# A grouped mixture of experts: result rows go back to their tokens by weighted one-hots on TensorE instead of through memory

## The chip, the cores and the metric

The kernel runs on one core of one Trainium2 chip. The metric is the device time of one execution in microseconds (us). All data are fp32.

## What is computed

One layer of a decoder trunk for 336 tokens (64 of a sample group, 16 learned ones, 256 of a prompt), each with 1024 channels. A retention branch and a convolution branch are merged, projected, added to the input and normalised; this gives x1. Then comes the part that the change touches, a mixture of 16 SwiGLU experts. A router picks for every token one group of four experts and in it the two best ones, with weights w that add up to 1. Cut to what matters:

```
gates[token, e] = w of e if e is one of the token's two experts, else 0
y = 0
for e in 16 experts:
    he = silu(x1 @ w_gate[e]) * (x1 @ w_up[e])
    y  = y + gates[:, e] * (he @ w_down[e])
out = layernorm(2**0.25 * x1 + y)
```

Each of the three weights of an expert is 1024 x 1024, 4 MB, so the experts' weights are 192 MB. The output y and the retention and convolution states are returned.

## The kernel before

The first half computes the two branches and x1 (token tiles of 112, three of them: `TT`, `NT`). Then the router's result is used to gather: for every expert the tokens that chose it are packed into slots, 64 (`LOW`) for most experts. The experts 2 to 15 are sorted by their count of tokens; those that stand at the positions 6 and 10 of the order of work (`WIDE_AT`) get the seats of the fullest ones, with 96 slots (`CAP`). If some expert has more tokens than its slots, a dense branch for all tokens and all experts runs instead (`dense_path`).

The gathered branch is written out by hand, one expert after the other, in the order of TensorE's program (`gathered_path`). The engines meet by counters: `group_done` counts TensorE's groups in a fixed order of names (`expert_groups`, `GAT`), and each of the eight PSUM banks has a counter of evacuations. A group `g{e}.{q}` is a quarter of the gate projection of expert e (256 of the 1024 input rows), `u` is up, `d` is down, `o` and `e` the same for the slots 64 to 95 of a wide expert. One quarter uses one weight block of 1 MB. `main` (line 900) does it as four matmuls: 64 slots are the stationary side, 512 weight columns move, and the two column halves n go to the lower and the upper 64 PSUM partitions. The profile has two records for each fp32 matmul, so a block has eight. For expert e TensorE runs: g.0, the transposes of the hidden rows of expert e - 1 (`h_turn`), u.0, the four down blocks of e - 1, g.1, u.1, the gather of expert e + 1 (`tokens`, group s: x1 times a 0/1 matrix `pk`, line 1257), g.2, u.2, the transposes of the gathered rows (`tokens_turn`, group x, line 880), g.3, u.3. VectorE (DVE) builds `pk` (`pick`, lines 1958 to 1962), copies x, and multiplies silu(gate) by up (`hidden`, line 1969). ScalarE (ACT) copies s, h and the results d and applies silu.

The weight blocks are loaded by the sync queue (line 596) into 19 slots in the order of their use; block i + 19 is issued when TensorE has read block i. Loads run ahead while x1 is still being computed.

The result rows of an expert: ACT copies them from bank 3 to one of two tiles `yo` (line 1489), GpSimd (POOL) stores them to a buffer `y_slots` in device memory (line 810; line 817 for the wide slots) and frees the tile when the store has landed. While the last expert runs, POOL fetches for every token its two rows by indirect DMA (line 825) into weight slots that have become free (`y_back`), and DVE adds them to 2**0.25 * x1 with their weights (line 2019). The last expert goes another way: a one-hot matrix with the weights (`picks_back`, built at line 1998) is turned by TensorE (`back`), the running sum is put into six banks by a matmul with the identity in the middle of the last down projection (`carried`, line 979), and `back` times the result rows is added there (line 1011: contraction over 64 slots, 112 tokens by 512 channels, the two halves on the lower and the upper 64 rows of the array). The closing layernorm reads the six banks.

Of the kernel before, what the change touches and what calls it, by code (L numbers as in the profile page):

```python
# [6 lines left out]
D = 1024  # L7
# [7 lines left out]
T = NS + NP  # L15
TT = 112
NT = T // TT
# [6 lines left out]
FIXED, WIDE_AT = 2, (6, 10)  # L24
# [159 lines left out]
def program(nc, x_prompt, x_sample, state_ret, state_conv, meta_tokens, w_in, b_in, w_ret_o, conv_w, conv_b,  # L184
# [10 lines left out]
    with ctx:  # L195
# [125 lines left out]
        yo = [at("yo0", tail_of_x, [128, 512]), at("yo1", tail_of_slot, [128, 512])]  # L321
# [3 lines left out]
        last_w = sb("last_w", [TT, 2, NT])  # L325
        last_q = sb("last_q", [TT, 2, NT])
        early_slot = sb("early_slot", [TT, 2, NT], mybir.dt.int32)
        early_w = sb("early_w", [TT, 2, NT])
        early_f = sb("early_f", [TT, 2, NT])
# [20 lines left out]
        most_i = sb("most_i", [TT, 1], mybir.dt.int32)  # L350

        base[0] = start["tab"] + 4 * TB["cos"][0]
        wide_t = sb("wide_t", [128, 512])
        picks_back = sb("picks_back", [TT, NT, 2, LOW])
        assert base[0] <= start["tab"] + 4 * TB["mean"][0]
        pk = at("pk", start["vec"], [TT, NT, CAP])
        back = at("back", start["csum"], [128, T])
# [52 lines left out]

        def expert_groups(e):
# [10 lines left out]
            names = g + ([f"7h{e - 1}"] + u + [f"7k{e - 1}"] * wide(e - 1) + o + down(e - 1) if e else u + o)  # L422
            for q in range(1, 4):
                names += sum(pair(q), [])
# [4 lines left out]
                if q == 1 and e == NE - 3:  # L429
                    names += ["2back"]  # L430
# [30 lines left out]
        y_back = [at(f"y_back{t}", slot_at[(BACK_AT + t) % NSLOT], [TT, 2, D]) for t in range(NT)]  # L461
# [19 lines left out]
        order_ready, y_begun, sg_wide, e_moved = (sem(n) for n in ("order_ready", "y_begun", "sg_wide", "e_moved"))  # L481
# [24 lines left out]
        gathered = [sem(f"gathered{t}") for t in range(NT)]  # L506
        picks_ready, back_ready, early_ready, summed = (sem(n) for n in ("picks_ready", "back_ready", "early_ready", "summed"))
# [3 lines left out]
        yo_stored, yo_free = sem("yo_stored"), sem("yo_free")  # L511
# [179 lines left out]
        def _(pool):  # L691
# [105 lines left out]
            with pool.If(pool.value_load(most_i[0:1, 0:1], min_val=0, max_val=T + CAP) <= CAP):  # L797

                pool.sem_inc(yo_free, 2)

                def rows_of(slots, at_, c0, c1):
                    return slots[FIRST_ROW[SEAT[at_]] + c0:FIRST_ROW[SEAT[at_]] + c1, :]

                stored = 0
                for e in range(NE - 1):
                    pool.wait_ge(*took(GAT, f"d{e}.3"))
                    alone(pool, waits_met)
                    to = rows_of(y_slots, e, 0, LOW)
                    for n in range(2):
                        pool.dma_start(to[:, 512 * n:512 * n + 512], yo[e % 2][LOW * n:LOW * n + LOW, :]).then_inc(yo_stored, 16)  # L810
                        stored += 16
                    if wide(e):
                        pool.wait_ge(*took(GAT, f"e{e}.3"))
                        alone(pool, waits_met)
                        to = rows_of(y_slots, e, LOW, CAP)
                        for n in range(2):
                            pool.dma_start(to[:, 512 * n:512 * n + 512], wide_t[32 * n:32 * n + 32, :]).then_inc(yo_stored, 16)
                            stored += 16
                    pool.wait_ge(yo_stored, stored)
                    pool.sem_inc(yo_free, 1)  # L820
                pool.wait_ge(early_ready, 1)
                pool.wait_ge(group_done, max(read_last(BACK_AT + t) for t in range(NT)))
# [4 lines left out]
                for t in range(NT):  # L827
                    pool.wait_ge(gathered[t], 32)

                last_bias(1, ln2_late)  # L830
# [4 lines left out]
        def _(pe):  # L835
# [47 lines left out]
            def gathered_path():  # L883
# [87 lines left out]

                def carried():

                    for t in range(NT):
                        for n in range(2):
                            room(FIN, f"f{t}{n}", 0)
                        pe.wait_ge(summed, t + 1)
                        for n in range(2):
                            pe.matmul(bank[FIN.bank[f"f{t}{n}"]][0:TT, :], ident[0:TT, 0:TT], y[:, t, 512 * n:512 * n + 512], start=True, stop=False)

                for e in range(NE):
# [4 lines left out]
                    for q in range(4):  # L986
                        main(f"g{e}.{q}", q, x)
                        if q == 0 and e:
                            h_turn(e - 1)
                        main(f"u{e}.{q}", q, x)  # L990
# [10 lines left out]
                        if q == 1 and e == NE - 3:  # L1001
                            pe.wait_ge(back_ready, NT)
                            turn(GAT, "back", 0, [(bank[2][:, t * TT:(t + 1) * TT], picks_back[:, t, :, :].rearrange("p n c -> p (n c)"), TT) for t in range(NT)])
                h_turn(NE - 1)
                down(NE - 1, carried)
                evacuated("back")
                evacuated(f"d{NE - 1}.3")
                for t in range(NT):
                    for n in range(2):
                        half = slice(LOW * n, LOW * n + LOW)  # L1010
                        pe.matmul(bank[FIN.bank[f"f{t}{n}"]][0:TT, :], back[half, t * TT:(t + 1) * TT], yo[(NE - 1) % 2][half, :],
# [280 lines left out]
        def _(act):  # L1292
# [181 lines left out]
            with act.If(act.value_load(most_i[0:1, 0:1], min_val=0, max_val=T + CAP) <= CAP):  # L1474
# [11 lines left out]
                def result(e):  # L1486
                    act.wait_ge(yo_free, e + 1)
                    b, ev = full(GAT, f"d{e}.3")
                    act.activation(yo[e % 2][:, :], b[:, :], ACT.Copy).then_inc(ev, 1)  # L1489
                    if wide(e):  # L1490
                        b, ev = full(GAT, f"e{e}.3")
                        if e != WIDE_AT[0]:
                            act.wait_ge(yo_free, WIDE_AT[WIDE_AT.index(e) - 1] + 3)
                        act.activation(wide_t[0:64, :], b[64:128, :], ACT.Copy).then_inc(e_moved, 1)

# [7 lines left out]
                for e in range(NE):  # L1503
# [5 lines left out]
                    if e == NE - 3:  # L1509
                        b, ev = full(GAT, "back")  # L1510
                        act.activation(back[:, :], b[:, 0:T], ACT.Copy).then_inc(ev, 1)
                    swish(e)
                hidden_turned(NE - 1)
# [37 lines left out]
        def _(dve):  # L1551
# [388 lines left out]
            with dve.If(most_now <= CAP):  # L1940
# [11 lines left out]
                def pick(e):  # L1952

                    n = CAP if wide(e) else LOW
                    if e > 1:
                        last = f"r{e - 1}" if wide(e - 1) else f"s{e - 1}"
# [7 lines left out]
                    dve.sem_inc(picks_ready, 1)  # L1964
# [19 lines left out]
                def apart():  # L1984

                    for k in range(2):
                        f, w = gs[:, 1 + k, :], gs[:, 3 + 2 * k, :]
                        start = float(FIRST_ROW[NE - 1])
                        link(dve.scalar_tensor_tensor(last_w[:, k, :], f, start, w, ALU.is_ge, ALU.mult))
                        link(dve.scalar_tensor_tensor(last_q[:, k, :], f, start, f, ALU.is_ge, ALU.mult))  # L1990
                        link(dve.tensor_tensor(early_w[:, k, :], w, last_w[:, k, :], ALU.subtract))
                        link(dve.tensor_tensor(early_f[:, k, :], f, last_q[:, k, :], ALU.subtract))
                    dve.tensor_copy(early_slot[:, :, :], early_f[:, :, :]).then_inc(early_ready, 1)
                    link(dve.tensor_tensor(last_w[:, 0, :], last_w[:, 0, :], last_w[:, 1, :], ALU.add))
                    link(dve.tensor_tensor(last_q[:, 0, :], last_q[:, 0, :], last_q[:, 1, :], ALU.add))
                    link(dve.tensor_scalar(last_q[:, 0, :], last_q[:, 0, :], float(FIRST_ROW[NE - 1]), None, ALU.subtract))
                    for t in range(NT):
                        dve.tensor_scalar(picks_back[:, t, :, :], row[:, 0:LOW].unsqueeze(1).to_broadcast([TT, 2, LOW]), last_q[:, 0, t:t + 1],
                                          last_w[:, 0, t:t + 1], ALU.is_equal, ALU.mult).then_inc(back_ready, 1)

                pick(1)
                for e in range(NE):
                    if e and wide(e - 1):
                        wide_turned(e - 1)
                        wide_result(e - 1)
                    if e < NE - 1:
                        tokens(e + 1)
                    if e < NE - 2:
# [4 lines left out]
                    if e == NE - 2:  # L2013
                        dve.tensor_scalar(y[:, :, :], x1[:, :, :], ALPHA, None, ALU.mult).then_inc(y_begun, 1)
                dve.wait_ge(y_begun, 1)
                for t in range(NT):
                    dve.wait_ge(gathered[t], 32)
# [123 lines left out]
```

## Time and profile before

| | us |
|---|---|
| median of 3 runs | 1071.37 |
| lowest and highest run | 1070.22, 1072.72 |
| the profiled execution, its own time | 1072.63 |
| its span, first to last instruction | 1070.8 |
| TensorE busy in the span | 996.7 |
| VectorE busy | 516.2 |
| ScalarE busy | 261.4 |
| GpSimd busy | 105.3 |

The span is 1.83 us shorter than the execution's own time. The mean granted TensorE clock over the span is 0.989 of 2.4 GHz. Busy time of TensorE is modelled at the ends of its records and says nothing of the use of the array. In the rows below, a timeline row joins neighbouring records of one kind: start, time from the first start to the last end (the last record's end lies some 0.16 us after the next could start), engine, line, operation, count, and in brackets the idle time before it and who ended it.

### The profile page before, as it was taken

How to read it: one execution, taken by the hardware profiler on the slowest of the kernel's cores; microseconds unless marked ns; L12 is line 12 of the kernel's file. 1: busy time of each engine (PE TensorE's matmuls, PEld its weight loads, DVE VectorE, ACT ScalarE, POOL GpSimd, SP SyncE). 2: the span in 40 equal slices, each digit the busy share in tenths (PEclk: the TensorE clock that was granted, in tenths of full speed). 3: DMA queues.
4: the chain of work that ended last, by engine and by line, in shares of the span. 5: the costliest groups of instructions: out<-in, count | busy, mean ns of one | idle time of the engine just before them, and what ended most of it. 6: DMA issues, size and time to landing. Idle time of an engine off the chain costs nothing.

```text
span 1070.8 us, 13752 instructions
## 1 busy us (share of the span) xinstructions
PE 996.7 (93%) x5384; PEld 612.3 (57%) x5384; DVE 516.2 (48%) x879; ACT 261.4 (24%) x341; POOL 105.3 (10%) x203
## 2 busy tenths in 40 slices
PE   3999999999999999999999999999998999888763
PEld 3986898599869877999875333333332323222211
DVE  4498889898978997765674111110101111000024
ACT  3433243224423341465322010100100001000002
POOL 3020211023001300400000000000000000000020
PEclk9999999999999999999999999999999999999978
DMA  9672585287529743976589999999999999999992
GB/s 221 192 248 91 211 272 200 79 270 270 182 79 303 267 137 131 278 250 236 184 328 393 408 410 410 409 410 410 409 410 410 409 409 410 409 410 410 409 307 77
DMA packets 117892, 314.72 MB, mean 294 GB/s; under 512 B 8170, under 2 KB 45466, under 8 KB 117808
## 3 DMA queue, kind: packets, MB, share of 16 engines
q1 hardware_dynamic: 101600, 263.95, 66.0%
q0 software_dynamic: 15952, 49.37, 14.0%
q8 instruction: 45, 0.74, 0.3%
q10 hardware_dynamic: 272, 0.47, 0.2%
q14 instruction: 23, 0.19, 0.0%
HBM read 288.98 MB, written 25.49 MB: 294 GB/s over the span
## 4 chain that ended last, share of the span: by engine, by line
PE 59%; DMA 14%; SPq 13%; DVE 11%; issue 2%; ACT 1%; DVEq 0%; ACTq 0%
PE bank L839 36%; PE bank L900 15%; SPq L596 12%; DMA wslot<-in_w_down_dram 6%; DMA wslot<-in_w_gate_dram 5%; DVE lo L1289 3%; DVE cT L1607 2%; PE bank L880 2%; PE bank L1257 2%; DMA raw<-in_w_in_dram 1%; DMA x_in<-in_x_prompt_dram 1%; PE bank L1145 1%; DVE st L1751 1%; ACT hi L1284 1%; PE bank L907 1%
## 5 line engine op out<-in xcount | busy, mean ns | idle before, releaser
L900 PE MATMUL bank<-wslot,xg 128*64 128x512 f32 x1024 | 236.0, 598 | 15.7 <-DMA wslot<-in_w_up_dram 7.9
L839 PE MATMUL bank<-xT_hi,hi 128*128 128x336 f32 x512 | 165.1, 322 | 3.0 <-DVE lo L1289 1.6
L839 PE MATMUL bank<-xT_hi,lo 128*128 128x336 f32 x512 | 163.1, 319 | 0.0
L839 PE MATMUL bank<-xT_lo,hi 128*128 128x336 f32 x512 | 162.9, 318 | 0.0
L1943 DVE COPY xg<-bank 128x512 f32<-128x512 f32 (+1 forms) x17 | 11.0, 659 | 310.7 <-PE bank L880 310.7
L900 PEld LDWEIGHTS bank<-wslot,xg 128*64 128x64 f32 x1024 | 68.6, 136 | 156.8 <-issue 125.6
L1289 DVE TENSOR_TENSOR lo<-raw,hi 128x2048 fp32r<-128x2048 f32 x56 | 128.3, 2290 | 61.1 <-ACT hi L1284 36.9
L1284 ACT ACTIVATE hi<-raw 128x2048 fp32r<-128x2048 f32 x47 | 90.0, 1914 | 197.3 <-PE bank L839 177.2
L900 PE MATMUL bank<-wslot,hT 128*64 128x512 f32 x512 | 120.0, 611 | 16.2 <-DMA wslot<-in_w_down_dram 16.2
L1607 DVE SCALAR_TENSOR_TENSOR cT<-W,vec,cT 128x336 f32<-128x336 f32 x240 | 118.6, 563 | 0.0
L839 PEld LDWEIGHTS bank<-xT_hi,hi 128*128 128x128 f32 x512 | 98.0, 191 | 4.1 <-DVE lo L1289 2.2
L839 PEld LDWEIGHTS bank<-xT_lo,hi 128*128 128x128 f32 x512 | 98.1, 192 | 0.1
L839 PEld LDWEIGHTS bank<-xT_hi,lo 128*128 128x128 f32 x512 | 97.9, 191 | 0.0
L900 PEld LDWEIGHTS bank<-wslot,hT 128*64 128x64 f32 x512 | 35.5, 139 | 96.0 <-issue 71.2
L810 POOL DMA_DIRECT2D y_slots<-yo x30 | 15.9, 534 | 434.9 <-ACT yo L1489 434.7
L839 PE MATMUL bank<-hi,xT_lo 128*112 128x512 f32 x144 | 56.4, 392 | 0.0
L1489 ACT ACTIVATE yo<-bank 128x512 f32<-128x512 f32 x16 | 9.6, 597 | 168.7 <-PE bank L900 168.7
L1751 DVE SCALAR_TENSOR_TENSOR st<-st,tab,bank 128x512 f32<-128x512 f32 x64 | 43.5, 743 | 4.1 <-PE bank L1145 4.1
L839 PE MATMUL bank<-sg_hi,hi 128*128 128x336 f32 x128 | 43.0, 336 | 0.0
L1257 PE MATMUL bank<-x,pk 112*64 112x512 f32 x180 | 41.3, 593 | 0.0
L839 PE MATMUL bank<-sg_lo,hi 128*128 128x336 f32 x128 | 40.5, 317 | 0.0
L839 PE MATMUL bank<-sg_hi,lo 128*128 128x336 f32 x128 | 40.5, 316 | 0.0
(287 smaller groups left out, 1156.5 us busy)
## 6 DMA issues: line engine op xcount, KB each, us to landing
wslot<-in_w_gate_dram SPq DMA_DIRECT2D x64, 1024.0 KB, 18.4
wslot<-in_w_up_dram SPq DMA_DIRECT2D x64, 1024.0 KB, 18.8
wslot<-in_w_down_dram SPq DMA_DIRECT2D x64, 1024.0 KB, 18.7
raw<-in_w_in_dram SPq DMA_DIRECT2D x40, 1024.0 KB, 6.3
st<-in_state_ret_dram POOLq DMA_DIRECT2D x32, 512.0 KB, 4.9
out_dram<-st POOLq DMA_DIRECT2D x32, 512.0 KB, 4.5
raw<-in_w_ret_o_dram SPq DMA_DIRECT2D x8, 1024.0 KB, 5.7
raw<-in_w_conv_o_dram SPq DMA_DIRECT2D x4, 1024.0 KB, 5.9
```

What stands on the lines that cost most here:

```text
L596: sp.dma_start(wslot[i % NSLOT][:, :].rearrange("p (i n) -> p i n", i=2), src).then_inc(w_full[i % NSLOT], 16)
L810: pool.dma_start(to[:, 512 * n:512 * n + 512], yo[e % 2][LOW * n:LOW * n + LOW, :]).then_inc(yo_stored, 16)
L839: i = pe.matmul(out, a, b, start=s, stop=e)
L880: i = pe.transpose(out, in_, ident[0:n, 0:n])
L900: last = pe.matmul(out[LOW * n:LOW * n + LOW, :], x[:, 2 * q + i, 0:LOW], w[:, i, n, :], start=q == 0 and i == 0, stop=q == 3 and i == 1)
L907: last = pe.matmul(out[32 * s:32 * s + 32, :], x, w, start=first, stop=end)
L1257: last = pe.matmul(bank[5][LOW * n:LOW * n + LOW, :], p[:, t, 0:LOW], x1[:, t, 512 * n:512 * n + 512], start=t == 0, stop=t == NT - 1)
L1284: act.activation(dst[:, hslot, :], src[:, slot, :], ACT.Copy).then_inc(ready, 1)
L1289: dve.tensor_tensor(l[:, u % RH, :], src[:, u % R, :], h[:, u % RH, :].bitcast(f32), ALU.subtract).then_inc(lready, 1)
L1607: ins = dve.scalar_tensor_tensor(out, src, tap, out, ALU.mult, ALU.add)
L1751: dve.scalar_tensor_tensor(st[:, s, p, :], st[:, s, p, :], hs[:, HGAM:HGAM + 1], b[:, :], ALU.mult, ALU.add).then_inc(e, 1)
L1943: return dve.tensor_copy(to.rearrange("p (n k) c -> p n k c", n=2), b.rearrange("p (k n c) -> p n k c", k=4, n=2))
```

## The change

Every expert's result rows now go the way that only the last expert's went. `yo` is one tile, there are no stores, no gathers and no `y_slots` rows. For expert e DVE builds `gains`, the 0/1 matrix `pk` of that expert times each token's weight for it (`weigh`; `pick` moves behind `hidden`). TensorE turns it (`back_turn`, three transposes into bank 7, before u.3 of the expert ahead), ACT copies it to `back`. While expert e + 1 runs, TensorE multiplies `back` by the result rows for the three token tiles, two matmuls each (`returned_rows`: after s, after x and after g.3), into the banks 3 and 4, and DVE adds both halves to `y_sum` (`gather_in`), which begins as 2**0.25 * x1. The carried matmul of the last expert reads `y_sum`. One expert has 96 slots instead of two; its slots 64 to 95 have a turn and matmuls of their own. The buffer for the software DMA descriptors is set to 2048 bytes per partition.

```diff
-FIXED, WIDE_AT = 2, (6, 10)
+FIXED, WIDE_AT = 2, (6,)
...
-                for e in range(NE - 1):
-                    pool.wait_ge(*took(GAT, f"d{e}.3"))
...
-                        pool.dma_start(to[:, 512 * n:512 * n + 512], yo[e % 2][LOW * n:LOW * n + LOW, :]).then_inc(yo_stored, 16)
...
-                for t in range(NT):
-                    for k in range(2):
-                        pool.indirect_dma_start(y_back[t][:, k, :], None, y_slots[0:FIRST_ROW[NE - 1], :], bass.IndirectOffsetOnAxis(early_slot[:, k, t:t + 1], 0)
-                                                ).then_inc(gathered[t], 16)
...
+                def back_turn(e):
+
+                    pe.wait_ge(gains_ready, e + 1)
+                    turn(GAT, f"b{e}", 0, [(bank[7][:, t * TT:(t + 1) * TT], gains[:, t, :, :].rearrange("p n c -> p (n c)"), TT) for t in range(NT)])
+                    if wide(e):
+                        turn(GAT, f"c{e}", 0, [(bank[6][0:64, t * TT:(t + 1) * TT], gains_wide[:, t, :, :].rearrange("p n c -> p (n c)"), TT) for t in range(NT)])
+
+                def returned_rows(e, t):
+
+                    if t == 0:
+                        evacuated(f"b{e}")
+                        evacuated(f"d{e}.3")
+                        if wide(e):
+                            evacuated(f"c{e}")
+                            evacuated(f"e{e}.3")
+                    for n in range(2):
+                        room(GAT, f"y{e}.{t}{n}", 0)
+                    for n in range(2):
+                        half = slice(LOW * n, LOW * n + LOW)
+                        i = pe.matmul(bank[3 + n][0:TT, :], back[e % 2][half, t * TT:(t + 1) * TT], yo[half, :], start=True, stop=not wide(e))
+                        if not wide(e):
+                            i.then_inc(group_done, 1)
+                    if wide(e):
+                        for n in range(2):
+                            half = slice(32 * n, 32 * n + 32)
+                            pe.matmul(bank[3 + n][0:TT, :], back_wide[half, t * TT:(t + 1) * TT], wide_t[half, :], start=False, stop=True).then_inc(group_done, 1)
...
                         main(f"g{e}.{q}", q, x)
                         if q == 0 and e:
                             h_turn(e - 1)
+                        if q == 3 and e:
+                            returned_rows(e - 1, 2)
+                        if q == 3 and e < NE - 1:
+                            back_turn(e + 1)
                         main(f"u{e}.{q}", q, x)
...
+                        if q == 0 and e == 0:
+                            back_turn(0)
+                        if q in (1, 2) and e:
+                            returned_rows(e - 1, q - 1)
...
+                def back_turned(e):
+                    b, ev = full(GAT, f"b{e}")
+                    act.activation(back[e % 2][:, :], b[:, 0:T], ACT.Copy).then_inc(ev, 1)
...
+                def weigh(e):
+
+                    if e == 1:
+                        dve.wait_ge(group_done, GAT.done("b0"))
+                    n = CAP if wide(e) else LOW
+                    link(dve.scalar_tensor_tensor(held[:, :, :], from_first[:, :, :], -0.5, gs[:, 3:6:2, :], ALU.is_gt, ALU.mult))
+                    link(dve.scalar_tensor_tensor(held[:, :, :], from_first[:, :, :], n - 0.5, held[:, :, :], ALU.is_lt, ALU.mult))
+                    link(dve.tensor_tensor(gain_of[:, :], held[:, 0, :], held[:, 1, :], ALU.add))
+                    for t in range(NT):
+                        i = dve.tensor_scalar(gains[:, t, :, :], pk[:, t, 0:LOW].unsqueeze(1).to_broadcast([TT, 2, LOW]), gain_of[:, t:t + 1], None, ALU.mult)
...
+                def gather_in(e, t):
+
+                    for n in range(2):
+                        b, ev = full(GAT, f"y{e}.{t}{n}")
+                        c = slice(512 * n, 512 * n + 512)
+                        dve.tensor_tensor(y_sum[:, t, c], b[0:TT, :], y_sum[:, t, c], ALU.add).then_inc(ev, 1)
...
+                pick(0)
+                weigh(0)
                 pick(1)
+                link(dve.tensor_scalar(y_sum[:, :, :], x1[:, :, :], ALPHA, None, ALU.mult))
+                weigh(1)
                 for e in range(NE):
                     if e and wide(e - 1):
                         wide_turned(e - 1)
                         wide_result(e - 1)
+                    if e:
+                        gather_in(e - 1, 0)
                     if e < NE - 1:
                         tokens(e + 1)
+                    if e:
+                        gather_in(e - 1, 1)
+                        gather_in(e - 1, 2)
+                    hidden(e)
                     if e < NE - 2:
                         pick(e + 2)
-                    if e == 5:
-                        apart()
-                    hidden(e)
+                        weigh(e + 2)
...
-    nc = _bacc.Bacc("TRN2", target_bir_lowering=False, num_devices=1)
+    nc = _bacc.Bacc("TRN2", target_bir_lowering=False, num_devices=1, dynamic_dma_scratch_size=2048)
```

## Rows read from the trace of the kernel before

**Rows 1.** Busy us by stretch: PE, PEld, DVE, ACT, POOL, clock, DMA share, GB/s

```profile
577.10:757.00 179.90, 179.35 (x872) 59.68 (x874) 22.55 (x71) 18.60 (x30) 6.37 (x12) 1.00 1.02 407
757.00:1038.00 281.00, 248.92 (x1183) 76.20 (x1181) 29.80 (x63) 23.61 (x40) 17.17 (x28) 0.99 1.03 404
...
1008.00:1044.00 36.00, 23.00 (x78) 6.21 (x75) 7.96 (x7) 1.79 (x3) 6.71 (x8) 0.81 1.02 334
```

**Rows 2.** Who waited for the weight loads of line 596: us, times

```profile
  PE bank L900: 31.1, 38
```

**Rows 3.** Timeline of PE, an ordinary expert without waits

```profile
590.10 0.66 PE L880 MATMUL bank<-tab,mid 128*128 128x128 f32 x4
...
595.99 0.66 PE L880 MATMUL bank<-tab,mid 128*128 128x128 f32 x4
596.57 1.94 PE L900 MATMUL bank<-wslot,xg 128*64 128x512 f32 x8
598.34 7.04 PE L900 MATMUL bank<-wslot,hT 128*64 128x512 f32 x32
605.21 3.60 PE L900 MATMUL bank<-wslot,xg 128*64 128x512 f32 x16
...
621.23 1.94 PE L900 MATMUL bank<-wslot,xg 128*64 128x512 f32 x8
```

**Rows 4.** DMA issues of the result rows: count, KB each, median us to landing

```profile
y_slots<-yo POOLq DMA_DIRECT2D x30, 128.0 KB, 5.4
...
y_back<-y_slots,early_slot POOLq DMA_INDIRECT x6, 13.1
```

**Rows 5.** Timeline of PE, the last blocks

```profile
1024.67 1.94 PE L900 MATMUL bank<-wslot,xg 128*64 128x512 f32 x8 [2.28 <-DMA wslot<-in_w_up_dram]
...
1031.38 3.68 PE L900 MATMUL bank<-wslot,hT 128*64 128x512 f32 x8 [3.27 <-DMA wslot<-in_w_down_dram]
1037.92 3.68 PE L900 MATMUL bank<-wslot,hT 128*64 128x512 f32 x8 [2.85 <-DMA wslot<-in_w_down_dram]
1041.53 6.33 PE L979 MATMUL bank<-x,tab 112*112 112x512 f32 x12
```

**Rows 6.** Timelines of PE and ACT around the first wide expert

```profile
695.18 1.94 PE L900 MATMUL bank<-wslot,xg 128*64 128x512 f32 x8
...
712.75 0.59 ACT L1480 ACTIVATE wide_t<-bank 64x512 f32<-64x512 f32 x1 [2.10 <-PE bank L950]
...
723.11 0.63 PE L880 MATMUL bank<-tab,mid 128*128 128x128 f32 x4 [0.55 <-DVE mid L1969]
...
737.84 1.92 PE L907 MATMUL bank<-wslot,xg 128*32 128x512 f32 x16
739.70 2.80 PE L1257 MATMUL bank<-x,pk 112*64 112x512 f32 x12
...
756.19 1.94 PE L900 MATMUL bank<-wslot,xg 128*64 128x512 f32 x8
```

**Rows 7.** Timeline of PE and its weight loads, the last expert's way back

```profile
1052.30 2.83 PE L1011 MATMUL bank<-yo,back 64*112 64x512 f32 x12 [0.85 <-ACT yo L1489]
1052.79 0.21 PEld L1011 LDWEIGHTS bank<-yo,back 64*112 64x112 f32 x2 [0.22 <-issue]
1053.22 0.21 PEld L1011 LDWEIGHTS bank<-yo,back 64*112 64x112 f32 x2 [0.22 <-issue]
```

**Rows 8.** The tile picks_back: durations ns min/median/max, first and last start

```profile
L880 PE MATMUL bank<-tab,picks_back x3: 259/259/315, 954.0 to 954.3; 112*128 112x112 f32 x3
```

**Rows 9.** Timeline of DVE, a pick, the last expert's one-hots, a product from a bank

```profile
578.28 0.17 DVE L1958 TENSOR_SCALAR from_first<-gs 112x6 f32<-112x6 f32 x1 [1.39 <-issue]
...
578.88 0.68 DVE L1962 SCALAR_TENSOR_TENSOR pk<-row,from_first,pk 112x64 f32<-112x64 f32 x3
...
594.39 0.69 DVE L1969 TENSOR_TENSOR mid<-bank,mid 128x512 f32<-128x512 f32 x1 [1.72 <-PE bank L900]
...
721.51 0.86 DVE L1998 TENSOR_SCALAR picks_back<-row,last_q,last_w 112x128 f32<-112x128 f32 x3
```

More of the change, by code:

```diff
@@ L409, in wide, with returned @@
             return e in WIDE_AT
+        def returned(e, t):
+            return [f"3y{e}.{t}0", f"4y{e}.{t}1"]
         def expert_groups(e):
@@ L421, in expert_groups @@
             g, u, o = pair(0)
-            names = g + ([f"7h{e - 1}"] + u + [f"7k{e - 1}"] * wide(e - 1) + o + down(e - 1) if e else u + o)
+            names = g + ([f"7h{e - 1}"] + u + [f"7k{e - 1}"] * wide(e - 1) + o + down(e - 1) if e else u + o + ["7b0"])
             for q in range(1, 4):
-                names += sum(pair(q), [])
+                g, u, o = pair(q)
+                names += g
+                if q == 3:
+                    names += returned(e - 1, 2) * (e > 0)
+                    if e < NE - 1:
+                        names += [f"7b{e + 1}"] + [f"6c{e + 1}"] * wide(e + 1)
+                names += u + o
                 if q == 1 and e < NE - 1:
@@ L428, in expert_groups @@
                     names += [f"6x{e + 1}"] + [f"2v{e + 1}"] * wide(e + 1)
-                if q == 1 and e == NE - 3:
-                    names += ["2back"]
+                if q < 3 and e:
+                    names += returned(e - 1, q - 1)
             return names + ([f"7h{e}"] + down(e) if e == NE - 1 else [])
@@ L480, in program @@
         w_full = [sem(f"w_full{i}") for i in range(NSLOT)]
[L481 removed]
+        order_ready, sg_wide, e_moved = (sem(n) for n in ("order_ready", "sg_wide", "e_moved"))
         mhi_ready, mlo_ready = sem("mhi_ready"), sem("mlo_ready")
@@ L505, in program @@
         most_ready = sem("most_ready")
-        gathered = [sem(f"gathered{t}") for t in range(NT)]
-        picks_ready, back_ready, early_ready, summed = (sem(n) for n in ("picks_ready", "back_ready", "early_ready", "summed"))
+        picks_ready, gains_ready = (sem(n) for n in ("picks_ready", "gains_ready"))
         y1_ready = sem("y1_ready")
@@ L1000, in gathered_path @@
                             tokens_turn(e + 1)
-                        if q == 1 and e == NE - 3:
-                            pe.wait_ge(back_ready, NT)
-                            turn(GAT, "back", 0, [(bank[2][:, t * TT:(t + 1) * TT], picks_back[:, t, :, :].rearrange("p n c -> p (n c)"), TT) for t in range(NT)])
+                        if q == 0 and e == 0:
+                            back_turn(0)
+                        if q in (1, 2) and e:
+                            returned_rows(e - 1, q - 1)
                 h_turn(NE - 1)
                 down(NE - 1, carried)
-                evacuated("back")
+                evacuated(f"b{NE - 1}")
                 evacuated(f"d{NE - 1}.3")
@@ L1010, in gathered_path @@
                         half = slice(LOW * n, LOW * n + LOW)
-                        pe.matmul(bank[FIN.bank[f"f{t}{n}"]][0:TT, :], back[half, t * TT:(t + 1) * TT], yo[(NE - 1) % 2][half, :],
+                        pe.matmul(bank[FIN.bank[f"f{t}{n}"]][0:TT, :], back[(NE - 1) % 2][half, t * TT:(t + 1) * TT], yo[half, :],
                                   start=False, stop=True).then_inc(group_done, 1)
@@ L1508, in _ @@
                         tokens(e + 1)
-                    if e == NE - 3:
-                        b, ev = full(GAT, "back")
-                        act.activation(back[:, :], b[:, 0:T], ACT.Copy).then_inc(ev, 1)
+                    if e == 0:
+                        back_turned(0)
                     swish(e)
+                    if e < NE - 1:
+                        back_turned(e + 1)
                 hidden_turned(NE - 1)
@@ L1955, in pick @@
                     if e > 1:
-                        last = f"r{e - 1}" if wide(e - 1) else f"s{e - 1}"
+                        last = f"c{e - 1}" if wide(e - 1) else f"b{e - 1}"
                         dve.wait_ge(group_done, GAT.done(last))
```

88 lines of the change are left out of this document (24 added, 64 removed).

## The prediction

> **What bounds the kernel now.** I read the page's slices first (DMA full over the whole second half, PE nearly so), then the busy time by stretch, the waits of TensorE (PE), and last TensorE's own timeline. The expert part begins at 577.07 us and runs in two regimes [rows 1]. From 577 to 757 us PE is busy for 179.35 of 179.90 us: it has a stock of weights and works at its own pace. From 757 to 1038 us it is busy for 248.92 of 281 us, and in both stretches the DMA share is full at 404 to 407 GB/s. PE waited 38 times, 31.1 us in all, for weight blocks [rows 2]. So the DMA stream sets the end now, and PE has slack, but only as much as those waits and what hangs on them. The change takes bytes off the DMA stream and puts matmuls on PE. The question is therefore whether PE's added work is more than its slack.
>
> PE's own pace is read where nothing waits [rows 3]. A block of weights (1 MB) is 8 records, two side by side; 32 records take 605.21 - 598.34 = 6.87 us, so two take 0.43 us and a block 1.72 us. One expert is 621.23 - 596.57 = 24.66 us. The DMA needs 1.049 MB / 0.407 = 2.58 us for a block, 30.9 us for an expert. PE's stock shrinks to nothing by 757 us, as the stretches show.
>
> **What goes.** (a) DMA traffic: 30 stores of 128 KB, 3.93 MB, and six gathers, each 112 rows of 4 KB, 2.75 MB [rows 4]. Together 6.7 MB, at 407 GB/s 16.4 us of the stream. Their issues on POOL and the waits behind them go too; POOL has nothing else there. The last weight block that PE waited for (at 1037.92 [rows 5]) could so be there at 1021.5.
>
> (b) If PE sets the end, it gets back everything that it lost to the stream:
> - the waits, 31.1 us, and the breaks themselves: a block that stands alone takes 1.94 from its first start to its last end [rows 5], in a row of blocks 1.72, so each wait costs 0.22 beyond what is counted as idle: 38 x 0.22 = 8.4 us;
> - the second wide expert. Its sibling lies in the stretch without DMA waits: 756.19 - 695.18 = 61.01 us for two experts against 2 x 24.66, so 11.7 [rows 6], of which 0.55 is a wait for DVE. Its down projection adds two units of four strips (1.86 each by 739.70 - 737.84, and 0.15 for the change of tile shape) and one turn of 0.5: 4.5. Without the wait 15.6 us;
> - that wait of 0.55, because the list of scalar operations that held DVE up (the function apart) is gone;
> - the slow clock. The last blocks take 3.68 instead of 1.94, and the carried matmuls 6.33 for 12 records instead of 5.3 [rows 5]; the stretch 1008 to 1044 was granted 0.81 on average, that is a part of it at 1.2 instead of 2.4 GHz, after PE had stood idle for blocks [rows 1]. A PE that doesn't wait keeps 2.4 GHz: 2 x 1.74 + 1.0 = 4.5 us.
> Sum 60.2. One cover is lost: before the last down projection ACT copies the turned hidden rows, now inside the DMA wait of 3.27 us; this costs some 0.85 (as the wait on ACT's eviction at 1052.30 [rows 7]). So 59.3 us come back at most.
>
> **What comes.** (c) Per returned expert six matmuls (three token tiles, two column halves), contraction 64 rows, output 112 x 512. The kernel already does exactly this for its last expert: line 1011, 12 records, 2.83 us, the loads of two records each starting 0.43 us apart (1052.79, 1053.22) [rows 7]. So the two halves run side by side and a pair costs 0.86. There the six stand in a row; the change puts each pair alone between units of another shape. The price of a change of shape: 16 four-strip records should take 1.72 and take 1.86 [rows 6], and the four transposes of a turn take 596.57 - 595.99 = 0.58 where four times a quarter of 0.43 is 0.43 [rows 3]; I take 0.15 per change. Pair 1 stands between the gather matmuls and weights: 0.86 + 2 x 0.15 = 1.16. Pair 2 follows the token turn, whose exit was paid anyway: 1.02. Pair 3 is followed by the turn of the one-hots, three transposes that the trace has as well (259 ns each, overlapped, some 0.11 apart as in the other turns) [rows 8]: 0.15 + 0.86 + 0.1 + 0.53 = 1.64. Sum 3.8 us per expert. A gain is excluded, since this is work that PE did not have. Bounds: 2.6 + 0.3 = 2.9 with no price for a change of shape, and 6 x 0.86 + 0.6 + 3 x 0.3 = 6.6 if the halves did not overlap. I take 3.8, since the overlap is measured in the same shape.
>
> (d) 14 experts (1 to 14) pay this: 53.4. Expert 15 pays without the turn: 3.2. Expert 0 has two turns: 1.3. The wide expert's return adds two more matmuls per tile (three times 0.86 + 0.15) and a turn of 0.5: 3.5; and its pair 1 one expert earlier needs bank 4, which ACT empties from 712.75 on, when the wide gather has ended, for 0.59 [rows 6]; PE could have gone on 0.16 earlier: 0.85 with the signal.
>
> (e) At the start DVE now does pick(0), weigh(0), pick(1), the scaling of y_sum and weigh(1) where it did pick(1). A pick is 578.28 to 579.56 = 1.3 us, the small operations of weigh 0.2 each with their links, the three one-hots 0.86 [rows 9]. DVE begins at 578.28, gains_ready falls at 578.28 + 1.3 + 0.6 + 0.9 = 581.1; PE arrives at 577.07 + 2 x 1.72 + 0.1 = 580.6. Wait 0.6. Behind it on PE stands everything; but pick(1) is not needed until 585.
>
> Sum: 53.4 + 3.2 + 1.3 + 4.35 + 0.6 = 62.9 us.
>
> (f) New waits that I cost at nothing. Pair 3 needs pair 2's banks back: DVE adds two halves of 0.69 (the form of hidden [rows 9]) behind the token copy, while PE runs one block. With the token turn at 590.1 [rows 3] as it is now: pair 2 ends at 591.8, the adds at 592.5 and 593.1, and PE is through with the block at 593.5: 0.4 us to spare, thin. If it fails, 0.2 to 1 us per expert, 3 to 15 us. Pair 3's adds end about when the up block does, so the product (hidden) is not late. ACT's additional copy (no more than the 0.59 of [rows 6]) stands behind the silu and before the next hidden turn, two blocks away. On DVE pick and weigh (3.3 us) move behind the product; the next thing that needs DVE comes 10 us later. The smaller store for POOL's descriptors touches only queues before 577 us: from nothing to some 5 us, the median landing of its 128 KB stores [rows 4], once, if one state load came late; I take 0, since these loads are issued one at a time and well ahead.
>
> A rule of the Trainium skill speaks against (c): page "TensorE: Matmul & The Clock Gate", Part 3, says that a weight load overlaps running matmuls only when it goes to another row group. By it the second pass of each half would pay its load. The rows at line 1011 show both passes of a half 0.43 us apart with loads of 0.21 in between [rows 7], so here it doesn't bind; what it would make is priced below.
>
> **The sum.** 62.9 - 59.3 = +3.6 us on the profiled execution's 1072.63, which is 1.26 above the median of 1071.37; against the median 1075.0. In this case PE bounds the whole expert part: it reaches the last-but-two block at about 1051.4 + 3.6 - 3.65 - 5.3 - 1.7 = 1044, the DMA has it from 1021.5, so 22 us are to spare and no weight is waited for. PE frees a slot every 28.5 / 12 = 2.37 us, DMA fills one in 2.58, so the stock shrinks by 0.2 us per block and is not used up. What comes after the last block is as before.
>
> **Rivals.**
> 1. Faster: the changes of shape cost nothing, so 2.9 instead of 3.8 per expert: 14 x 0.9 + 1 gained, -10 us, 1061. For it: line 1011 shows no seam between pairs. Against: each seam in rows 3 and 6 shows 0.1 to 0.15. Half the price gives 1068.
> 2. Slower: pair 3 waits for DVE. From 0.4 us later than worked out in (f) it is on PE's path in every expert; at 0.5 us each 15 x 0.5 = 7.5, at 1 us 15: 1082 to 1090. For it: the spare is thin, and semaphores and branches are estimated. Against: DVE is idle most of the time [rows 1].
> 3. The two halves don't overlap when alone, 6.6 per expert: 15 x 2.8 = 42, 1117. Against: the six of line 1011 begin after a wait of 0.85, and 12 records in 2.83 us leave no room for a first pair that runs one after the other [rows 7].
> 4. Loads exposed: two loads of 0.21 [rows 7] per pair that nothing covers, 45 pairs: 19 us, 1094. Against: the same rows, where they are covered. The rule above would make this.
> 5. DMA stays the bound and its 16 us are won: 1055. It needs PE's whole addition under 59.3 - 16.4 = 43 us, 2.7 per expert, less than the bare matmuls and turn (2.9). Nearly excluded.
> 6. The change doesn't gather at all: with one wide expert the dense branch is taken if a second expert has more than 64 rows. Worked out from the reference's inputs, the fullest experts have 70, 58 and 55 rows, so the gathered branch stays; else gate and up alone are 16 x 16 x 24 = 6144 matmuls of 336 columns, at half of 0.43 us per 512 columns 0.87 ms more.
>
> **Chances.** Forecast (1070 to 1079) 0.54; rival 1 and its half price 0.16; rival 2 0.20; rival 3 0.02; rival 4 0.03; rival 5 0.04; rival 6 0.01. The range 1066 to 1088 takes in the half price of rival 1 and most of rival 2. About 0.2% (2.1 us, 1069.2 to 1073.5) is what a measurement of this kernel can tell from no change. Within it falls a fifth of the forecast's mass and a part of rival 1's, 0.2; faster gets the rest of rival 1, rival 5 and a little of the forecast's lower end, 0.19; slower the remaining 0.61.
>
> **What would show it.** Right: PE's waits for weights after 757 us nearly gone, the period of an ordinary expert 28 to 29 us from the second to the last, PE busy about 0.99 until 1050, granted clock 1.0 throughout, the last weights landed 20 us before their use. Wrong in (c): the records of a pair 0.43 apart in starts instead of in twos, or a gap before the next weights above 0.15. Wrong in (f): PE idle before pair 3 with DVE's add as releaser. Wrong in (e): a wait over 1 us at 581. If waits for weights remain, the bound is not PE and the forecast falls to rival 5's side.

## The result and the profile after

| | before | after |
|---|---|---|
| median, us | 1071.02 (6 runs) | 1078.91 (6 runs) |
| lowest to highest, us | 1070.22 to 1072.72 | 1077.56 to 1082.58 |
| profiled execution, us | 1072.63 | 1078.35 |
| its span, us | 1070.8 | 1076.5 |
| expert part: first weight matmul to the last expert's return, us | 475.23 | 478.35 |

By the medians the kernel became 7.9 us slower; the ratio is 1.008, 95% interval 1.0065 to 1.0095 (7.0 to 10.2 us). The forecast was 3.6 us slower, range 1066 to 1088. So the sign and the range held, and 1078.91 lies at the very edge of the forecast's own band (1070 to 1079); the size was off by 4.3 us. The table shows at once where to look. In the two profiled executions, which differ by 5.7 us, the expert part, about which the whole prediction argues, grew by 3.12 us (577.07 to 1052.30 before; 579.55 to 1057.90 after). Nearly all of the rest, 2.48 us, lies ahead of it. The first weight matmuls before (the return at 1052.30 stands in [rows 7]):

```profile
577.07 7.09 PE L900 MATMUL bank<-wslot,xg 128*64 128x512 f32 x32 [0.69 <-ACT xg L1471]
```

and the first weight matmuls and the last expert's return after:

```profile
579.55 3.65 PE L877 MATMUL bank<-wslot,xg 128*64 128x512 f32 x16 [0.69 <-ACT xg L1480]
...
1057.90 2.83 PE L1020 MATMUL bank<-yo,back_odd 64*112 64x512 f32 x12 [0.79 <-ACT yo L1497]
```

One thing told ahead of the prediction is to be corrected: the weight blocks go through 21 slots, not 19. No term of the sum rests on it.

First the same stretches as in [rows 1], of the kernel after: length, then busy time of PE, PEld, DVE, ACT and POOL (records), granted clock, DMA share, GB/s.

```profile
577.10:757.00 179.90, 178.07 (x834) 59.12 (x834) 50.82 (x146) 20.07 (x35) 0.00 (x0) 1.00 1.02 403
757.00:1038.00 281.00, 281.00 (x1325) 90.08 (x1323) 69.10 (x166) 27.34 (x48) 0.00 (x0) 1.00 0.99 392
1008.00:1044.00 36.00, 34.97 (x159) 11.00 (x155) 8.82 (x14) 2.95 (x6) 0.00 (x0) 1.00 0.64 230
1038.00:1057.00 19.00, 17.43 (x68) 5.60 (x64) 2.86 (x5) 1.19 (x2) 0.00 (x0) 1.00 0.00 0
```

From 757 to 1038 us PE is busy for all of the 281 us, where [rows 1] has 248.92. The bound has changed hands, from the DMA stream to PE. The clock near the end is 1.00 (2.4 GHz) where it was 0.81. The DMA is busy for 0.64 of 1008 to 1044 and not at all from 1038: the stream ends some 20 us before PE needs its last blocks (at 1053.46). VectorE's busy time has more than doubled; the waits show what that costs, 0.4 us once.

The waits of PE in the whole execution (line, releaser, us in total, times, longest):

```profile
PE bank L857 <- DMA x_in<-in_x_prompt_dram: 13.6, 2, 13.0
PE bank L1066 <- DMA v2rows<-in_b_in_dram: 3.5, 1, 3.5
...
PE bank L968 <- ACT wide_t L1489: 0.8, 1, 0.8
...
PE bank L857 <- DVEq L1996: 0.4, 1, 0.4
```

No row names a weight slot: the 31.1 us of [rows 2] are gone. The wait for the wide expert's rows (0.8) and that for the first weighted one-hots (0.4) are the prediction's 0.85 and 0.6. But the second row is new. PE waited 3.5 us for `v2rows`, a small load near the start, which nothing in the expert part touches.

An ordinary expert on PE after, beside [rows 3] (line 968 is the return, line 857 a turn, line 1266 the gather):

```profile
600.63 1.94 PE L877 MATMUL bank<-wslot,xg 128*64 128x512 f32 x8
...
609.26 3.60 PE L877 MATMUL bank<-wslot,xg 128*64 128x512 f32 x16
612.70 2.75 PE L1266 MATMUL bank<-x,pk 112*64 112x512 f32 x12
615.37 1.11 PE L968 MATMUL bank<-yo,back_even 64*112 64x512 f32 x4
616.42 3.65 PE L877 MATMUL bank<-wslot,xg 128*64 128x512 f32 x16
620.00 0.66 PE L857 MATMUL bank<-tab,mid 128*128 128x128 f32 x4
...
623.50 1.11 PE L968 MATMUL bank<-yo,back_even 64*112 64x512 f32 x4
624.55 0.51 PE L857 MATMUL bank<-tab,gains 112*128 112x112 f32 x3
624.99 3.65 PE L877 MATMUL bank<-wslot,xg 128*64 128x512 f32 x16
...
629.16 1.94 PE L877 MATMUL bank<-wslot,xg 128*64 128x512 f32 x8
```

No row of this stretch has a bracket, so nothing waits. The period is 629.16 - 600.63 = 28.53 us; the prediction has 24.66 + 3.8 = 28.46. Each pair holds PE for 1.04 or 1.05 (615.37 to 616.42), and the weights behind it take 3.58 to the next start instead of the 3.44 that 16 records take in a row (609.26 to 612.70). The four weight loads of a pair are through 0.28 us after its start, and no other load falls into it:

```profile
615.37 0.28 PEld L968 LDWEIGHTS bank<-yo,back_even 64*112 64x112 f32 x4 [0.81 <-issue]
```

Now the start. POOL in the first 31 us, before:

```profile
3.92 3.00 POOL L694 DMA_DIRECT2D vrows<-in_conv_w_dram  x2
...
7.46 0.54 POOL L694 DMA_DIRECT2D v2rows<-in_b_in_dram  x1
```

and after, where the buffer for POOL's descriptors has 2048 bytes:

```profile
12.04 1.52 POOL L702 DMA_DIRECT2D vrows<-in_conv_w_dram  x1 [8.19 <-issue]
21.53 1.51 POOL L702 DMA_DIRECT2D vrows<-in_conv_w_dram  x1 [7.97 <-issue]
...
29.93 0.56 POOL L702 DMA_DIRECT2D v2rows<-in_b_in_dram  x1 [6.34 <-issue]
```

The same loads, in the same order; but POOL stands still three times, 8.19 + 7.97 + 6.34 = 22.5 us, and issues `v2rows` at 29.93 instead of 7.46. The load itself is quicker there, 2.5 us from issue to landing against 13.2 before, so it lands 11.8 us later, not 22.5: at 32.4 instead of 20.7. Before, PE used it at 31.39, 10.7 us after it had landed; now PE has need of it at about 28.9, before it is even issued:

```profile
28.61 0.32 PE L816 MATMUL bank<-xT_hi,lo 128*128 128x336 f32 x1
32.44 0.47 PE L1066 MATMUL bank<-tab,vrows 72*128 72x72 f32 x4 [3.51 <-DMA v2rows<-in_b_in_dram]
...
33.88 0.48 PE L816 MATMUL bank<-xT_lo,hi 128*128 128x336 f32 x1
34.16 0.48 PE L816 MATMUL bank<-xT_hi,lo 128*128 128x336 f32 x1
```

And the granted clock in a stretch ahead of the wait and in one behind it (the columns of [rows 1]):

```profile
24.00:29.00 5.00, 4.93 (x32) 4.65 (x31) 0.00 (x0) 0.00 (x0) 0.00 (x0) 1.00 0.71 208
33.40:36.40 3.00, 3.00 (x12) 2.97 (x11) 0.00 (x0) 2.83 (x8) 0.64 (x2) 0.50 0.70 184
```

Behind the 3.51 us PE ran at 0.50, the 1.2 GHz level, for about ten records: these start 0.28 us apart (33.88, 34.16 and so on) instead of the 0.155 of the stretch ahead (32 starts in 5 us), another 1.3 us. The stall cost about 4.8 us in this execution. The difference of the two profiled executions shows less ahead of the experts (579.55 - 577.07 = 2.5), since PE's wait for the input x took 13.6 us here and 15.6 in the one before.

### The profile page after: what moved, and what is told of

It reads as the page before. It is cut to its first block, busy times and chain, and to the rows that moved or that the text cites. A ratio compares the mean times of both kernels' runs of the same rounds, so it can differ in the third digit from the quotient of the medians.

```text
span 1076.5 us, 14176 instructions
## 1 busy us (share of the span) xinstructions
PE 1030.9 (96%) x5508; PEld 626.6 (58%) x5508; DVE 582.0 (54%) x1048; ACT 266.4 (25%) x354; POOL 81.9 (8%) x163
## 4 chain that ended last, share of the span: by engine, by line
PE 82%; DVE 11%; issue 3%; DMA 2%; ACT 1%; POOL 1%; DVEq 0%; POOLq 0%; ACTq 0%; SPq 0%
PE bank L816 35%; PE bank L877 31%; PE bank L968 4%; PE bank L1266 4%; PE bank L857 4%; DVE lo L1298 3%; DVE cT L1621 2%; DMA raw<-in_w_in_dram 1%; PE bank L884 1%; PE bank L1154 1%; DVE st L1765 1%; ACT hi L1293 1%; DVE o_tok L1727 1%; POOL vrows L702 1%; PE bank L983 0%
## 5 line engine op out<-in xcount | busy, mean ns | idle before, releaser
L2003 DVE TENSOR_TENSOR y_sum<-bank,y_sum 112x512 f32<-112x512 f32 x90 | 58.0, 686 | 254.9 <-PE bank L968 244.0
L877 PE MATMUL bank<-wslot,hT 128*64 128x512 f32 x512 | 113.2, 593 | 0.7 <-ACT hT L1493 0.7
L803 POOL TENSOR_TENSOR x<-x,ln_late 112x1024 f32<-112x1024 f32 x1 | 2.3, 2335 | 506.8 <-DVE x L2061 506.8
```

The costliest lines, as they stand in the source:

```text
L877: last = pe.matmul(out[LOW * n:LOW * n + LOW, :], x[:, 2 * q + i, 0:LOW], w[:, i, n, :], start=q == 0 and i == 0, stop=q == 3 and i == 1)
L2003: dve.tensor_tensor(y_sum[:, t, c], b[0:TT, :], y_sum[:, t, c], ALU.add).then_inc(ev, 1)
```

## The experiments

The theory behind the first four runs (S and D in the expectations): D, the expert part went as predicted, PE taking over as the bound; S, what is missing comes from the small descriptor buffer, at the start. The rivals are told in each expectation. The kernel before ran beside all of them, 1071.81 us by the median of 29 runs for the first four and 1072.28 of 9 for the last two.

### The small buffer alone

The kernel before, with one argument of the change:

```diff
-    nc = _bacc.Bacc("TRN2", target_bir_lowering=False, num_devices=1)
+    nc = _bacc.Bacc("TRN2", target_bir_lowering=False, num_devices=1, dynamic_dma_scratch_size=2048)
```

> The kernel before, with only the buffer for POOL's DMA descriptors cut to 2048 bytes per partition. Theory S (the small buffer costs at the start): in the profile after, POOL stands still three times before 30 us (8.2, 8.0, 6.3 us), the last bias rows land late and PE waits 3.5 us for them at 32 us and then runs 10 records at half the clock; so this kernel is 4 to 5 us slower than the one before, 1075 to 1076. Rival P (the whole excess of the change lies in the expert part): no difference, 1071.

Measured: 1075.66 us, ratio 1.003 (1.0016 to 1.0043), so 1.7 to 4.6 us, 3.2 in the middle, somewhat less than the 4 to 5 expected. Its profile has the wait of the kernel after (waits of PE):

```profile
PE bank L1057 <- DMA v2rows<-in_b_in_dram: 4.7, 1, 4.7
```

and POOL's stops stand in its timeline:

```profile
12.77 1.52 POOL L694 DMA_DIRECT2D vrows<-in_conv_w_dram  x1 [8.85 <-issue]
23.45 1.51 POOL L694 DMA_DIRECT2D vrows<-in_conv_w_dram  x1 [9.15 <-issue]
...
32.22 0.55 POOL L694 DMA_DIRECT2D v2rows<-in_b_in_dram  x1 [6.71 <-issue]
```

The buffer alone makes the wait and a loss that can be measured. Its runs spread from 1070.84 to 1078.28: the fastest show nearly no loss. That fits a load that comes late by a few us or just in time, but only one execution was profiled, and that one is among the slower (1077.24 us; its experts begin at 580.81).

### The change without the small buffer

The kernel after with the full descriptor buffer. The room comes from two of the 21 weight slots, which now hold `y_sum` and a tile `back`:

```diff
-                   + [raw_at + 8192 * i for i in range(6)] + [m_at, cT_at + 16384, cT_at + 24576, ln_at, x1T_at])
+                   + [raw_at + 8192 * i for i in range(6)] + [m_at, ln_at, x1T_at])
...
-        y_sum = sb("y_sum", [TT, NT, D])
-        back_odd = sb("back_odd", [128, T])
+        y_sum = at("y_sum", cT_at + 16384, [TT, NT, D])
+        back_odd = at("back_odd", cT_at + 16384 + 4 * NT * D, [128, T])
...
-    nc = _bacc.Bacc("TRN2", target_bir_lowering=False, num_devices=1, dynamic_dma_scratch_size=2048)
+    nc = _bacc.Bacc("TRN2", target_bir_lowering=False, num_devices=1)
```

> The changed kernel with the descriptor buffer back at its former size; the room comes from two of the 21 weight slots, in which y_sum and one tile of the turned one-hots now lie. Theory S: the 4 to 5 us of the start come back and what is left is PE's sum, +3.1 to 3.6 us on the kernel before: 1074 to 1075. PE has over 15 us of weights in stock throughout, so 19 slots cost nothing. Rival P: no change from 1079. Rival W (fewer slots matter): waits for weights appear and it is above 1079.

Measured: 1074.49 us, ratio 1.0018 (1.0002 to 1.0035): 0.2 to 3.8 us slower than before, 2.7 by the medians. This is the prediction's own case, whose sum is 3.6. Its waits of PE have no row for `v2rows` and none for a weight slot. Its expert part, from the first to the last of these two rows:

```profile
575.29 3.65 PE L877 MATMUL bank<-wslot,xg 128*64 128x512 f32 x16 [0.69 <-ACT xg L1480]
...
1053.65 2.83 PE L1020 MATMUL bank<-yo,back_odd 64*112 64x512 f32 x12 [0.79 <-ACT yo L1497]
```

1053.65 - 575.29 = 478.36, and 478.35 in the kernel after. So the buffer touches nothing but the start (579.55 against 575.29, 4.26 us), and 19 slots are as good as 21 when PE is the bound. The 4.26 compares two single executions: in the six profiled with the full buffer the experts begin between 574.93 and 577.07, in the two with the small one at 579.55 and 580.81.

### One wide expert, the way back as before

```diff
-FIXED, WIDE_AT = 2, (6, 10)
+FIXED, WIDE_AT = 2, (6,)
```

> The kernel before with one expert of 96 slots instead of two, nothing else. Theory D (the DMA stream sets its end): 15.6 us of PE's work go and the waits for weights swallow them, 1071 within 1 us; the waits grow from 31 to about 45 us. Rival: PE's work counts, and it is 5 to 15 us faster.

Measured: 1072.12 us, ratio 0.9999 (0.999 to 1.0009): nothing. What became of the work that PE no longer does is in the wait of the weight loads' line (us, times):

```profile
  PE bank L900: 41.6, 56
```

[rows 2] has 31.1 in 38. PE waits 10.5 us more, and 18 waits more at 0.22 for the broken rows of blocks make 4.0: 14.5 us, where the prediction put the second wide expert at 15.6. (Smaller differences are left out of this, among them a new wait of 1.35 for VectorE's sum.) It is real PE time, and worth nothing until PE is the bound.

### No stores and no gathers, the rest as before

The kernel before without its way through memory:

```diff
-                    for n in range(2):
-                        pool.dma_start(to[:, 512 * n:512 * n + 512], yo[e % 2][LOW * n:LOW * n + LOW, :]).then_inc(yo_stored, 16)
-                        stored += 16
...
-                        pool.indirect_dma_start(y_back[t][:, k, :], None, y_slots[0:FIRST_ROW[NE - 1], :], bass.IndirectOffsetOnAxis(early_slot[:, k, t:t + 1], 0)
...
-                        i = dve.scalar_tensor_tensor(y[:, t, :], y_back[t][:, k, :], early_w[:, k, t:t + 1], y[:, t, :], ALU.mult, ALU.add)
+                        i = dve.scalar_tensor_tensor(y[:, t, :], y[:, (t + 1) % NT, :], early_w[:, k, t:t + 1], y[:, t, :], ALU.mult, ALU.add)
```

> The kernel before without the 30 stores, the 4 wide stores and the 6 gathers; the additions of the gathered rows read other rows of the same shape, so the result rows of 15 experts are left out of the sum. Theory D: the stream loses 6.7 to 6.9 MB, 16 to 17 us at 407 GB/s, and the end follows: 1054 to 1055. Rival: the stores ran beside the weights at no cost and only the gathers delayed the last blocks (2.75 MB, 6.7 us): 1064.

Measured: 1049.56 us, ratio 0.9795 (0.9782 to 0.9809), so 22 us. The expectation had 16 to 17, and was too low. Its waits for weights:

```profile
PE bank L884 <- DMA wslot<-in_w_down_dram: 7.6, 12, 1.0
PE bank L884 <- DMA wslot<-in_w_gate_dram: 4.7, 8, 0.7
PE bank L884 <- DMA wslot<-in_w_up_dram: 3.1, 5, 0.6
```

and the last blocks on its PE, beside [rows 5]:

```profile
1011.40 1.94 PE L884 MATMUL bank<-wslot,xg 128*64 128x512 f32 x8 [0.62 <-DMA wslot<-in_w_up_dram]
...
1015.53 3.65 PE L884 MATMUL bank<-wslot,hT 128*64 128x512 f32 x16 [0.69 <-ACT hT L1468]
1019.12 5.40 PE L963 MATMUL bank<-x,tab 112*112 112x512 f32 x12
```

15.4 us of waits stay, 25 times; the other 15.7 are gone, with 13 breaks of 0.22 (2.9). In the down projection two blocks now take 3.65 where [rows 5] has 3.68 for one, and the carried matmuls 5.40 instead of 6.33: the clock did not fall, which is the prediction's 4.5 us. Together 23.1. Against it stands the wait of 0.69 for the turned hidden rows, which lay inside a DMA wait before: 22.4. The expert part is 21.8 shorter (575.51 to 1028.95, 453.44 against 475.23); the two profiled executions differ by 1072.63 - 1049.27 = 23.4, of which 1.6 lie ahead of the experts. The stream lost 6.9 MB (314.72 to 307.77 over the trace), 17 us at 407 GB/s. So the shorter stream gives more than its bytes, and the 4.5 us of clock would cover most of the difference.

### The returns in larger groups

If PE is the bound, the changes of tile shape are what is left to save. This is the kernel of the second experiment with pairs 2 and 1 (tiles 1 and 0) in one row behind the gather, the turn of the one-hots behind that of the tokens, and pair 3 behind both. For this the first pairs go to other banks, and there is a third tile `back`:

```diff
-            return [f"3y{e}.{t}0", f"4y{e}.{t}1"]
+            return [f"{6 if t == 1 else 3}y{e}.{t}0", f"{7 if t == 1 else 4}y{e}.{t}1"]
...
-                        if q == 3 and e:
-                            returned_rows(e - 1, 2)
-                        if q == 3 and e < NE - 1:
-                            back_turn(e + 1)
...
                             tokens_turn(e + 1)
+                            back_turn(e + 1)
...
-                        if q in (1, 2) and e:
-                            returned_rows(e - 1, q - 1)
+                        if q == 1 and e:
+                            returned_rows(e - 1, 1)
+                            returned_rows(e - 1, 0)
+                        if q == 2 and e:
+                            returned_rows(e - 1, 2)
```

> The changed kernel with the large descriptor buffer, and TensorE's added work put together: the pairs of token tiles 1 and 0 in one run after the gather (banks 6, 7 and 3, 4), the turn of the one-hots right behind the token turn (the same shape), pair 2 behind it; a third tile for the turned one-hots. Same matmuls, fewer changes of tile shape. Theory T (PE bounds the whole expert part, and alone standing pairs pay 0.3 us each for the changes): per expert 2.0 for the two pairs, 1.35 for turn and third pair, 3.35 instead of 3.87; the period falls from 28.53 to 28.0 us, and the wait of 0.8 for the wide gather's bank goes; 14 x 0.52 + 0.8 = 8 us less than with the large buffer alone, 1066 to 1067, and 5 us below the kernel before. Rival N: the changes cost nothing on their own, the period stays at 28.5, 1074. Rival D: the weight stream is the bound at that point and waits for weights come back, above 1068.

Measured: 1066.33 us, ratio 0.9951 (0.9937 to 0.9964), so 3.9 to 6.8 us faster than before. An ordinary expert on its PE:

```profile
595.71 1.94 PE L876 MATMUL bank<-wslot,xg 128*64 128x512 f32 x8
...
610.45 1.97 PE L968 MATMUL bank<-yo,back_even 64*112 64x512 f32 x8
612.36 3.65 PE L876 MATMUL bank<-wslot,xg 128*64 128x512 f32 x16
...
616.43 0.45 PE L856 MATMUL bank<-tab,gains 112*128 112x112 f32 x3
616.82 1.12 PE L968 MATMUL bank<-yo,back_even 64*112 64x512 f32 x4
...
623.75 1.94 PE L876 MATMUL bank<-wslot,xg 128*64 128x512 f32 x8
```

The period is 28.04, against 28.53: 0.49 less with three changes of shape fewer, 0.16 each (the prediction took 0.15). The expert part is 7.8 us shorter than in the second experiment (1045.48 - 574.93 = 470.55). The fourteen periods from the second expert to the last (595.71 to 1007.57 against 596.37 to 1015.40) make 7.2 of them, with the wait of 0.8 for the wide rows, which is gone too; the first and the last expert make the other 0.6.

### The carried sum in PE's last gaps

The fifth experiment's kernel, with two of the three tiles of `carried` put where PE waits for the last product and for its turned rows:

```diff
-                def carried():
+                def carried(tiles=(2,)):
 
-                    for t in range(NT):
+                    for t in tiles:
...
+                carried((1,))
                 h_turn(NE - 1)
+                carried((0,))
                 down(NE - 1, carried)
```

> The same, and the identity matmuls that carry the sum for token tiles 1 and 0 moved from the middle of the last down projection into PE's two waits just before it (0.89 us for DVE's product, 0.69 us for ACT's copy of the hidden rows). Theory T: PE is the bound to the end, so filling the two waits shortens the end by 1.3 to 1.6 us: 1065 to 1066. Rival: the last weights are not there yet, and the waits turn into waits for weights: no gain.

Measured: 1065.13 us, ratio 0.9933 (0.992 to 0.9947). The end of its PE:

```profile
1030.84 1.97 PE L983 MATMUL bank<-y_sum,tab 112*112 112x512 f32 x4
1032.64 0.60 PE L856 MATMUL bank<-tab,mid 128*128 128x128 f32 x4
1033.08 1.88 PE L983 MATMUL bank<-y_sum,tab 112*112 112x512 f32 x4
1034.90 3.65 PE L876 MATMUL bank<-wslot,hT 128*64 128x512 f32 x16
...
1044.83 2.83 PE L1022 MATMUL bank<-yo,back_even 64*112 64x512 f32 x12 [0.79 <-ACT yo L1499]
```

The waits of 0.89 and 0.69 that the kernel after has here are filled, and the expert part is 468.92, 1.6 us shorter. By the medians the step from the fifth kernel is 1.2 us, and the two intervals overlap. It is faster than both kernels, 0.7% below the one before. Not tried: building the turned one-hots on VectorE, so that their turn (0.44 us of PE per expert, 624.55 to 624.99) goes.

## Why the prediction was right in sign and short in size

- **The bound, (a) and (b): right.** No weight is waited for after, PE is full, and the clock stays at 2.4 GHz. Its single pieces hold as well: waits, breaks and clock in the run without stores (22.4 by the prediction's prices with the lost cover at 0.69, 21.8 measured over the expert part), the second wide expert in the run with one (14.5 against 15.6).
- **The price of a return, (c): right.** 28.53 - 24.66 = 3.87 us per expert against 3.8. The 0.15 for a change of shape came out as 0.16 when three of them were taken away.
- **The start of the experts and the wide expert, (d) and (e): right.** 0.36 us for the one-hots against 0.6, 0.78 for the wide rows against 0.85; the cover lost in (b) cost 0.69 against 0.85. The expert part grew by 3.1 us where the sum has 3.6.
- **VectorE in time, in (f): right.** That was rival 2. Between the token copy and pair 2's additions VectorE idles for 0.35 us, and pair 3 has no wait. Its timeline:

```profile
620.70 0.69 DVE L1957 COPY xg<-bank 128x512 f32<-128x512 f32 x1 [2.89 <-PE bank L857]
621.74 1.29 DVE L2003 TENSOR_TENSOR y_sum<-bank,y_sum 112x512 f32<-112x512 f32 x2 [0.35 <-PE bank L968]
```

  The additions end at 623.03 and pair 3 starts at 623.50: 0.47 us to spare, forecast 0.4.
- **The descriptor buffer, in (f): wrong.** "From nothing to some 5 us ... I take 0, since these loads are issued one at a time and well ahead." The choice of 0 was wrong, and that the bound of 5 held was luck: it came from the landing time of 128 KB stores, and what happened is that POOL stood still for 22.5 us and PE waited and then ran at half the clock. The loads were well ahead with the old buffer (`v2rows` landed 10.7 us before its use); with the new one that lead is spent. Measured alone the buffer costs 3.2 us (1.7 to 4.6); in the kernel after, 4.26 by the start of the experts against the same kernel with the full buffer. This is the mis-sized term: with it the sum is 3.6 + 3.2 to 4.3 = 6.8 to 7.9, and 7.9 was measured by the medians.
- **Two slips in the sums, both small.** The second wide expert's down projection adds 4.4 by its own terms (2 x 1.86 + 0.15 + 0.5), not 4.5, so (b) is 0.1 too large. The traffic taken away is 6.9 MB and not 6.7, since the four stores of the wide rows were left out; no term of the sum rests on that.
- **The other rivals.** The loads of the pairs are not exposed (rival 4): with two loads of 0.21 uncovered a pair would hold PE for 0.86 + 0.42 = 1.28 at least, and it holds it for 1.05. Its loads all lie in its first 0.28 us (at 615.37), and two pairs in one run hold PE for 1.91 (610.45 to 612.36 in the fifth experiment), so what is paid is paid per run and not per pair. So the rule of the Trainium skill that the prediction weighed ("TensorE: Matmul & The Clock Gate", Part 3) does not bind the lone pairs either. Nor do the halves run one after the other (rival 3, 1.72 for a pair). Rival 1, no price for a change of shape, is refuted by the fifth experiment, whose period fell with fewer of them. Rival 5 needed a PE that still waits for weights; rival 6 a dense branch that the timeline doesn't have.

What stays open: why POOL stands still for just 6 to 9 us each time. That it waits for room in the buffer until earlier descriptors are used up is the likely reading; the trace says only "issue".

## What to carry to other kernels

Traffic taken off the stream that sets the end is worth at most the slack of the engine that is next, so sum that engine's added work against its waits, the breaks they make and the clock they cost, before counting bytes. When TensorE is the bound, put matmuls of one tile shape side by side: here three changes of shape fewer per expert turned a loss into a gain. A side edit that makes room (a smaller buffer) is a change of its own: find who issues through it, how late that may become, and which load has the shortest lead.

## What the runs showed of the hardware that was not expected

- With 2048 bytes for its descriptors POOL stood still for 6.3 to 9.2 us ahead of some of its loads, though each is small; with the full buffer the trace has no such stop there.
- A wait of 3.51 us between two full stretches was followed by about 3 us at a granted clock of 0.50. So the late load cost over a third more than the wait itself.
- Two fp32 matmuls of 64 rows on the upper and the lower half of the array run side by side even as a single pair between units of another shape: 1.05 us, against 0.86 in a row. One after the other they would take 1.72, an estimate from four records of 0.43.
- Removing 6.9 MB, 17 us of the stream at 407 GB/s, gave 22 us; some 4.5 of these are PE's clock, which no longer fell at the end.
